# Rows of four modulation pieces and five transfers moved in a hybrid decoder layer

**Profiler page.** How to read it: one execution, slowest core, us unless ns; L and a number is a source line. 1 busy time by engine, 2 the same in 40 slices (tenths; PEclk the granted TensorE clock), 3 DMA queues, 4 the chain that set the end, 5 groups by cost and what they waited for, 6 DMA issues and landing times.

```text
span 439.9 us, 8323 instructions; the slowest of 8 cores (433.9 to 439.9 us)
## 1 busy us (share of the span) xinstructions
PE 421.6 (96%) x3627; PEld 391.8 (89%) x3627; DVE 203.1 (46%) x391; ACT 88.5 (20%) x187; POOL 33.7 (8%) x68
## 2 busy tenths in 40 slices
PE   9699999999989999899999999999999999999992
PEld 9476667999989999779997999997999999999992
DVE  0354469897792943694681554417550000000025
ACT  1233248221114330233013220004000000000004
POOL 0000000000002000623330000203000000000000
PEclk9999999999998999999999999999999999999998
DMA  7999982709856986706999999999943999998001
GB/s 217 306 309 304 278 260 76 218 0 277 298 193 196 333 292 261 254 4 241 306 338 311 344 343 337 337 335 343 350 152 121 327 331 322 346 332 328 1 0 52
DMA packets 16421, 109.70 MB, mean 249 GB/s; under 512 B 3736, under 2 KB 6496, under 8 KB 9856
## 3 DMA queue, kind: packets, MB, share of 16 engines
q1 hardware_dynamic: 14352, 102.77, 69.8%
q0 software_dynamic: 976, 4.85, 3.4%
q10 hardware_dynamic: 1056, 1.54, 1.2%
HBM read 107.37 MB, written 1.75 MB: 248 GB/s over the span
## 4 chain that ended last, share of the span: by engine, by line
PE 84%; DMA 6%; DVE 6%; ACT 2%; issue 1%; SPq 0%; DVEq 0%; ACTq 0%
PE ps L1183 28%; PE ps L1382 17%; PE ps L1071 10%; PE ps L1394 9%; PE ps L1153 7%; DMA hx<-in_x 3%; DMA slot<-in_ada 3%; PE ps L1359 2%; PE ps L1235 2%; PE ps L1058 2%; PE ps L1222 1%; DVE slot L765 1%; DVE adasum L765 1%; PE ps L1326 1%; PE ps L1038 1%
## 5 line engine op out<-in xcount | busy, mean ns | idle before, releaser
L1183 PE MATMUL ps<-hown,slot 128*128 128x136 f32 (+2 forms) x704 | 85.7, 282 | 0.0
L1183 PEld LDWEIGHTS ps<-hown,slot 128*128 128x128 f32 x704 | 84.6, 191 | 0.5 <-issue 0.4
L1382 PE MATMUL ps<-h,slot 128*128 128x136 f32 x640 | 75.9, 279 | 0.0
L1382 PEld LDWEIGHTS ps<-h,slot 128*128 128x128 f32 x640 | 74.9, 190 | 0.2 <-issue 0.2
L984 DVE TENSOR_TENSOR ff<-ps,sil 128x272 f32<-128x272 f32 x11 | 4.9, 442 | 93.6 <-PE ps L1382 84.9
L1394 PE MATMUL ps<-ff,slot 128*128 128x136 f32 x352 | 42.6, 279 | 0.0
L1394 PEld LDWEIGHTS ps<-ff,slot 128*128 128x128 f32 x352 | 41.6, 190 | 0.0
L1153 PE MATMUL ps<-wvhi,hhi 128*128 128x260 f32 x128 | 36.7, 287 | 0.0
L765 DVE SCALAR_TENSOR_TENSOR slot<-slot,ct 128x512 f32<-128x512 f32 x49 | 36.6, 746 | 0.0
L765 DVE SCALAR_TENSOR_TENSOR adasum<-slot,ct,adasum 128x512 f32<-128x512 f32 x49 | 36.6, 746 | 0.0
L1153 PE MATMUL ps<-wvhi,hlo 128*128 128x260 f32 x128 | 36.3, 283 | 0.0
(11 more groups left out here) (227 smaller groups left out, 531.6 us busy)
## 6 DMA issues: line engine op xcount, KB each, us to landing
slot<-in_gu SPq DMA_DIRECT2D x11, 2048.0 KB, 18.3
slot<-in_ada SPq DMA_DIRECT2D x8, 2048.0 KB, 11.8
slot<-in_g SPq DMA_DIRECT2D x6, 2048.0 KB, 10.4
slot<-in_dn SPq DMA_DIRECT2D x11, 1024.0 KB, 16.0
slab<-in_ada SPq DMA_DIRECT2D x4, 2048.0 KB, 15.0
slot<-in_cv SPq DMA_DIRECT2D x3, 2048.0 KB, 11.3
slot<-in_br SPq DMA_DIRECT2D x3, 2048.0 KB, 14.6
hx<-in_x SPq DMA_DIRECT2D x8, 516.0 KB, 18.7
```

Of the source, the lines that this page charges most:

```text
L1183: m = mm(o, w[:, k, t * P:(t + 1) * P], x[:, k, :], start=k == 0, stop=k == depth - 1)
L1382: m = mm(ps[:, b, (t % 2) * N:(t % 2 + 1) * N], w[:, k, t * P:(t + 1) * P], h2[:, k, :], start=k == 0, stop=k == KD - 1)
```

**Timings so far.**

| | us |
|---|---|
| time before, median of 3 runs | 442.16 (441.35 to 443.05) |
| the profiled execution's own time | 441.7 |
| its span on the slowest core (core 2) | 439.9 |
| spans of the eight cores | 433.9 to 439.9 |
| PE busy, of 439.9 | 421.6 (96%) |
| DVE busy | 203.1 (46%) |
| ACT busy | 88.5 (20%) |
| mean DMA rate | 249 GB/s |

**Reference program.**

```python
def token_mixers(h, ...):
    z = h @ lp['w_in']                       # q, k, v, forget, conv b/c/h, pool, gates
    lf = log_sigmoid(z[..., OFF_F:OFF_CB] + lp['b_forget'])
    att = causal_forget_attention(q, k_all, v_all, d_all[:, P:], d_all, pos, k_pos)
    conv_out = gb * dwconv3(gc * z[..., OFF_CH:OFF_P])
    pool_out = (trailing means - p) @ lp['pool_w'] * lp['pool_scale']
    merged = (gates0 * (att @ lp['w_br_attn']) + gates1 * (conv_out @ lp['w_br_conv'])
              + gates2 * (pool_out @ lp['w_br_pool']))
    return merged @ lp['w_o'], new_state

def decoder_layer(x, c, ...):
    mod = jax.nn.silu(c) @ lp['ada_w'] + lp['ada_b']
    sh1, sc1, g1, sh2, sc2, g2 = jnp.split(mod, 6, axis=-1)
    mix, st = token_mixers(x * (1 + sc1) + sh1, ...)
    x = layer_norm(ALPHA * x + g1 * mix, ...)
    a, b = jnp.split((x * (1 + sc2) + sh2) @ lp['w_gate_up'], 2, axis=-1)
    x = layer_norm(ALPHA * x + g2 * ((silu(a) * b) @ lp['w_down']), ...)
```

**Modification.** The rows of piece 4 move from step 48 to 42 of the value products, those of piece 5 from 84 to 78, those of piece 6 from 114 to 110; the transpositions and ScalarE's copies follow. The rows of piece 7 move from step 140 of the values into the query product, ahead of its second tile, and its transposition ahead of the fourth; ScalarE's copy for it goes behind the forget values' Ln. Of the six transfers that ScalarE issued ahead of Exp only `blk` stays; the other five are issued behind the first eviction of `cc`.

```diff
--- before.py
+++ after.py
@@ -120,7 +120,7 @@
 
 ADA_BY_DVE = (4, 5, 6, 7, 8, 9, 11)
 ADA_SUMS = {j: sum(2 * KD for i in ADA_BY_DVE if i < j) for j in range(4, NADA + 1)}
-ADA_IN_V = {48: 4, 84: 5, 114: 6, 140: 7}
+ADA_IN_V = {42: 4, 78: 5, 110: 6}
 SUM_BEFORE = {6: 4, 7: 5, 9: 8, 11: 9}
 ROWS_AT = {8: (7, 2 * P), 9: (3, 0), 11: (7, 2 * N)}
 COLS_AT = {9: (3, P), 11: (7, 2 * N)}
@@ -559,21 +559,22 @@
                 else:
                     A.copy(val[:, b, VF:HALF], ps[:, at, 0:HALF - VF]).then_inc(s["v_ev"], 1)
                     A.copy(zt[:, b, :], ps[:, at, HALF - VF:VF]).then_inc(s["v_ev"], 1)
-            act.wait_ge(s["kown_done"], HP + 1)
-            act.dma_start(out["k_own"], kown[:, :, :]).then_inc(s["out_k"], 16)
-            act.wait_ge(s["v_ev"], 3 * KD)
-            act.dma_start(out["v_own"], val[:, KD - 1, :]).then_inc(s["out_v"], 16)
-            act.wait_ge(s["vs_ev"], 3)
-            act.dma_start(out["v_new"], vnew[:, :]).then_inc(s["out_vn"], 16)
             act.dma_start(blk[:, :], a["blk"]).then_inc(s["blk_in"], 16)
-            act.dma_start(poolw[:, :, :], a["poolw"]).then_inc(s["pw_in"], 16)
-            act.dma_start(ax[:, :, :], a["xown"]).then_inc(s["xown_in"], 16)
-
-
             act.wait_ge(s["e_pre"], 1)
             link(A.activation(et[:, :, :], et[:, :, :], ACT.Exp))
             A.activation(et[:, :, :], et[:, :, :], ACT.Ln, bias=1.0).then_inc(s["e_done"], 1)
-
+            modrow_copy(7)
+
+
+            def outputs():
+                act.wait_ge(s["kown_done"], HP + 1)
+                act.dma_start(out["k_own"], kown[:, :, :]).then_inc(s["out_k"], 16)
+                act.wait_ge(s["v_ev"], 3 * KD)
+                act.dma_start(out["v_own"], val[:, KD - 1, :]).then_inc(s["out_v"], 16)
+                act.wait_ge(s["vs_ev"], 3)
+                act.dma_start(out["v_new"], vnew[:, :]).then_inc(s["out_vn"], 16)
+                act.dma_start(poolw[:, :, :], a["poolw"]).then_inc(s["pw_in"], 16)
+                act.dma_start(ax[:, :, :], a["xown"]).then_inc(s["xown_in"], 16)
 
             for b in range(2):
                 act.wait_ge(*(used("wq", 0) if b else (s["q_done"], 1)))
@@ -588,6 +589,8 @@
             for b in range(2):
                 act.wait_ge(s["cc_done"], b + 1)
                 A.copy(cc[:, 2 * b:2 * b + 2, :], pair(2 + 2 * b, CST + N)).then_inc(s["cc_ev"], 1)
+                if b == 0:
+                    outputs()
             act.wait_ge(s["nl8_done"], 3)
             act.dma_start(out["lf_own"], nl8[:, NP - OWN:T]).then_inc(s["out_lf"], 16)
             def exp(h):
@@ -1187,7 +1190,7 @@
                         m.then_inc(s[done], 1)
 
             own, own_c, own_p = hown[:, :, HALO:], hown[:, :, HALO - CST:], hown[:, :, :]
-            gemm(("wq", 0), 4, own, (0, 1), "q_done", ([v_evicted(12)], [v_evicted(13)]), before={1: lambda: ada_t(7)})
+            gemm(("wq", 0), 4, own, (0, 1), "q_done", ([v_evicted(12)], [v_evicted(13)]), before={1: lambda: ada_rows(7), 3: lambda: ada_t(7)})
             forget_t()
             gemm(("cv", 0), 4, own_c, (2, 3), "cc_done", ([v_evicted(14)], [v_evicted(15)]))
             gemm(("cv", 1), 4, own_c, (4, 5), "cc_done", ([v_evicted(16)], [("nl8_done", 3)]))
```

**Predicted.** TensorE, busy for 96% of the span, sets the time, which is the slowest core's. Core 2 less 3.9 us gives 436.0, but core 0 ends near 437.2, so the likely gain is 2.7 us: 439.4 us, range 437.4 to 441.6.

**After the run.** The kernel needs nearly the same time, 0.35% less.

The changed kernel takes 440.4 us (median of 23 runs) against 442.1 us for the kernel before (median of 23): 1.7 us less. The ratio is 0.9965, with a 95% interval from 0.9955 to 0.9975, which is 1.5 us.

A forecast was written before the change was run, and what follows sets the result against it.

The forecast's parts named there:

- The stop goes: On core 2, TensorE's 2.25 us wait for VectorE's piece 7 sums and 1.7 us low clock go; up to 3.9 us.
- The query product hides the wait: Piece 7's rows, behind four value steps and a quarter of the query product, come about 2.8 us later, more than the wait.
- The sums end 1 to 2 us sooner: VectorE's sums of piece 7 should end 1 to 2 us earlier, piece 5's slot being freed six steps sooner.
- The transposition of piece 7 finds its row copy: Ln on ScalarE should end some 3 us earlier relative to the values, about 2 us before the query product's last quarter.
- The gain of the slowest core: Core 0 ends near 437.2 us against 436.0 for core 2, so the likely gain is about 2.7 us, not 3.9.
- the strongest way to a slower kernel: Earlier row step outruns VectorE's sums or ScalarE's copy; the 2.25 us stop recurs, about 446 us; slower by over 0.5%: 0.06.

The follow-up runs named there:

- the evened start: 20 more warming products at the start: on the kernel before 441.92 us, ratio 0.9993; on the changed kernel 439.32 us, ratio 0.9941.

**Why the prediction was right in its range and too high in its gain.**

The prediction was 439.4 us, a gain of 2.7 us; measured were 440.4 us and a gain of 1.7 us (1.5 us by the ratio). Times within the span are counted from each core's first instruction. The touched stretch is TensorE's time from the first value product to the first transposition of the forget values, which holds all that the change moves; what lies behind it, the rest, takes 296.8 to 297.1 us on every core of both kernels.

**The stop goes: right.** The prediction said that the 2.25 us for which TensorE stood still on core 2, waiting for VectorE's sums of modulation piece 7, would go, and with them 1.7 us at a lower granted clock. They went: the touched stretch took 64.6 us on core 2 and 64.4 on core 4 before, and 60.7 to 60.8 on all eight cores after, at full clock. This is the main cause of the faster time, and what brings it is the new place of piece 7's rows. With these rows in the query product (the 64 matmuls behind the values) and those of pieces 4 to 6 at their old steps the stretch was 60.7 us on all cores and the kernel took 440.5 us. With the rows of pieces 4 to 6 sooner and those of piece 7 left in the values it took 442.0 us, with stops of 0.95 to 1.56 us on four cores. The sooner steps and the moved transfers were each taken back in a run of its own (four of the five transfers), and neither was needed; they were not taken back together.

**The query product hides the wait: right.** The prediction said that the rows come 2.8 us later in TensorE's work, which is more than the wait. Counted from the first value product, TensorE now comes to them after 54.4 to 54.6 us instead of 51.6, and the sums have ended after 53.4 at the latest. The cost is 0.2 us: the fastest core before, which had no stop, took 60.6 us for the touched stretch, and every core now takes up to 60.8.

**The sums end 1 to 2 us sooner: right in the mean, and not needed.** On average over the cores the sums of piece 7 ended 52.6 us after the first value product before and 51.2 after, but on single cores of the changed kernel they still took 53.4. Piece 7's transfer is issued 2 us sooner everywhere; from there to the first of the sums it took 10.0 to 12.6 us before and 10.7 to 14.3 after.

**The transposition of piece 7 finds its row copy: right.** ScalarE makes this copy behind Exp and Ln. On the slowest core Ln ended 3.9 us and the copy 4.2 us after the start of the query product, and the transposition came after 6.3. This does not hang on the moved transfers as much as the prediction thought: with four of the five back ahead of Exp the kernel took 440.0 us, and one core of eight waited 0.26 us. The Trainium skill, in "ScalarE: Activation LUTs", section "What ACT_TABLE_LOAD costs", puts a switch of tables at about 2.66 us with its drain. In this trace the load takes 1.28 us and the Exp starts 0.02 us behind it, so by the measurement the two switches cost 2.6 us here and not 5.3. By an estimate from the page's figure the copy would have ended some 2.8 us later, 6.9 us after the start of the query product, too late for the transposition.

**The gain of the slowest core: mis-sized, 1.7 us instead of 2.7.** This is the term that missed: that core 0, which spans 438.3 us and stands still for 1.04 us at full clock, would then be the last to end, near 437.2 us. With the change the slowest core spans 438.6 us (median of 24 executions), and in none of them less than 437.4. Three things bear on it.

- It took the starts of one execution as fixed. The values start 75.2 to 80.9 us after the first instruction, by core, ahead of anything changed. In the profiled execution of the kernel before the latest core happened to start at 79.7 us; in the one of the changed kernel the latest started at 80.9, and in the profiled executions of three trial kernels that have the same code up to there at 80.9, 81.2 and 81.4. In the changed kernel every core's span is its start plus 60.8 us of touched stretch plus 296.9 us of rest, so the slowest is simply the one that starts last: 80.9 + 357.7 = 438.6. The draw of the starts makes up about 1.2 us, more than the whole miss. Before, the cores with a stop of over 2 us, where the change is worth 3.6 to 3.8 us, had started at 78.3 and 78.5. The latest ones, at 79.1 and 79.7, had stopped for about 1 us, and to them the change is worth 1.5 and 0.9 us.
- It looked at core 0 alone. Core 6 spans 438.3 us too and had stopped for only 0.85 us, so with the same starts it would have ended last, at 79.7 + 357.7 = 437.4, which is 0.2 us over the 437.2.
- It overlooked a second stop on core 0, which works the other way. TensorE's weight load for the first transposition of the forget values waited 0.56 us, because Exp and Ln stood behind transfers that held ScalarE's queue for 4.1 us. The touched stretch of core 0 was 62.3 us, so the change is worth 1.5 us to it and not 1.0. The rows of core 0 before:

```profile
131.78 0.40 PE L1038 MATMUL ps<-adasum,rowsel 128*2 128x128 f32 x8 [1.04 <-DVE slot L765]
...
141.35 0.77 PEld L1161 LDWEIGHTS ps<-cst,zt 128*8 128x8 f32 x8 [0.56 <-DVE zt L806]
```

That the starts decide what the change is worth was tried, and is supported but not settled. With 20 more warming products at the start (matmuls whose result nothing reads), which keep the clock up and bring all cores' values to between 78.2 and 79.7 us, the times are 441.9 us without the change and 439.3 with it: 2.6 us apart by the medians and 2.3 by the ratios, instead of 1.7 and 1.5. The slowest core then spans 439.8 us (median of nine executions) against 437.4 (of three), 2.4 us apart instead of 1.5. The step from 1.5 to 2.3 lies within the intervals of the times.

The prediction named as the strongest way to a slower kernel a stop of the same size at the rows of piece 4, 5 or 6. It did not come: none of these rows had any idle time ahead of it on any core.

The chances leaned too far. A gain of over 0.5% was given 0.60 and the measured one is 0.35%; with the slowest core read as the one that starts last, and a gain of about 1.5 us, "within 0.5%" would have been the likelier class. That the time still fell inside the range of 437.4 to 441.6 us owes something to the width of the range, which ends only 0.6 us short of the 442.2 us of no gain.

**What to carry to other kernels.**

On several cores the time is the largest sum of start and stops, not the largest stop: write each core's span as start, touched stretch and rest, and take the gain from the cores that start late, with the spread of the starts over executions in mind and not as one profile drew it. A wait for another engine is best taken away by placing the waiting step behind work that TensorE has anyway: with piece 7's rows behind a quarter of the query product no core stopped at them, while starting the producer sooner still left stops on the four cores where its transfer landed late. When a stop is priced, look for a second one behind it in the same stretch: on core 0 before, and on three cores with only the sooner steps, it was the transposition of the forget values behind Exp and Ln, whose weight load waited 0.56 to 1.13 us.

**What the runs showed of the hardware.**

- A stop does not always bring a low clock. In the kernel before, with and without the evened start, TensorE's stops of 2.25, 2.09, 2.42 and 1.93 us at the rows of piece 7 were followed by a granted clock below 1.00 (0.68 to 0.95 over stretches of 3 or 6 us). Stops of 1.04 and 1.67 us, one of 1.97 us (with 20 more warming products at the start of the kernel before), and those of 1.39 to 1.56 us in the kernel with only the rows of pieces 4 to 6 sooner were followed by 1.00 throughout.
- The issue of one transfer of 256 KB from ScalarE's queue, the prompt values' output, held the queue for 0.44 to 0.50 us on the eight cores of the changed kernel with four transfers put back ahead of Exp, and for 0.62 to 2.21 us on those of the kernel before, where it is issued at the same place behind the values. Why was not tried.
- Keeping TensorE at 20 more matmuls that nothing reads in the first 16 us made the start of the values on the changed kernel's latest core 1.2 us earlier (79.7 instead of 80.9 us) and on its earliest 3 us later (78.2 instead of 75.2 us), in one execution each; its time went from 440.4 to 439.3 us. The kernel before gained nothing by it: its latest core starts at 79.7 us either way, and its time was 441.9 against 442.0 us.
